# The mixer's order of work: later copy-outs, earlier turnings and query parts, one tile moved

**Profiler page.** How to read it: one execution, slowest core, us unless ns; L and a number is a source line. 1 busy time by engine, 2 the same in 40 slices (tenths; PEclk the granted TensorE clock), 3 DMA queues, 4 the chain that set the end, 5 groups by cost and what they waited for, 6 DMA issues and landing times.

```text
span 730.3 us, 10484 instructions
## 1 busy us (share of the span) xinstructions
PE 680.1 (93%) x3585; PEld 559.6 (77%) x3585; DVE 440.6 (60%) x901; ACT 374.1 (51%) x633; POOL 123.3 (17%) x155
## 2 busy tenths in 40 slices
PE   2999999999999999999999999999999999999970
PEld 2767878866768888888878788788888888887850
DVE  3547665631565655566545334443469999999945
ACT  6445555611244434445544222423437999998923
POOL 5650000000000000002121111222211221122130
PEclk9999999999999999999999999999999999999995
DMA  9696110154211031210213131444859999999295
GB/s 255 170 407 195 58 58 3 57 172 147 71 57 58 1 120 41 87 58 1 87 59 101 59 101 58 174 172 148 297 218 357 407 364 345 351 368 356 99 172 174
DMA packets 68214, 118.41 MB, mean 162 GB/s; under 512 B 10603, under 2 KB 44494, under 8 KB 68164
## 3 DMA queue, kind: packets, MB, share of 16 engines
q1 hardware_dynamic: 59392, 95.20, 38.1%
q0 software_dynamic: 8032, 20.42, 8.8%
q10 hardware_dynamic: 740, 2.15, 0.7%
HBM read 105.73 MB, written 19.92 MB: 172 GB/s over the span
## 4 chain that ended last, share of the span: by engine, by line
PE 83%; DVE 7%; DMA 4%; issue 3%; ACT 2%; POOL 0%; DVEq 0%; SPq 0%; POOLq 0%; ACTq 0%
PE bank L1872 21%; PE bank L1874 20%; PE bank L1873 20%; PE bank L2048 5%; PE bank L2036 3%; DMA x<-y_dram 3%; PE bank L2143 2%; PE bank L2234 2%; PE bank L2192 2%; DMA xm<-in_x 1%; PE bank L2020 1%; PE bank L2069 1%; DVE w_lo L1487 1%; PE bank L2021 1%; PE bank L2013 1%
## 5 line engine op out<-in xcount | busy, mean ns | idle before, releaser
L1872 PE MATMUL bank<-hT_hi,w_hi 128*128 128x512 f32 (+1 forms) x384 | 154.8, 403 | 2.0 <-DVE kT L1348 1.2
L1874 PE MATMUL bank<-hT_hi,w_lo 128*128 128x512 f32 (+1 forms) x384 | 150.3, 391 | 0.0
L1873 PE MATMUL bank<-hT_lo,w_hi 128*128 128x512 f32 (+1 forms) x384 | 150.0, 391 | 0.0
L1487 DVE TENSOR_TENSOR w_lo<-raw,w_hi 128x1024 fp32r<-128x1024 f32 (+2 forms) x68 | 81.4, 1198 | 104.4 <-ACT w_hi L1078 104.1
L1872 PEld LDWEIGHTS bank<-hT_hi,w_hi 128*128 128x128 f32 (+1 forms) x384 | 71.7, 187 | 18.4 <-issue 2.6
L1078 ACT ACTIVATE w_hi<-raw 128x1024 fp32r<-128x1024 f32 (+2 forms) x68 | 67.2, 990 | 33.4 <-PE bank L1874 26.7
L1874 PEld LDWEIGHTS bank<-hT_hi,w_lo 128*128 128x128 f32 (+1 forms) x384 | 71.5, 186 | 16.4
L1873 PEld LDWEIGHTS bank<-hT_lo,w_hi 128*128 128x128 f32 (+1 forms) x384 | 71.7, 187 | 14.1
L1110 ACT ACTIVATE prob<-prob,negmax 128x128 f32<-128x128 f32 (+1 forms) x80 | 44.9, 561 | 69.1 <-DVE negmax L1446 68.6
L1446 DVE CUSTOM_DVE_ANT_0 prob<-bank,master 128x128 f32<-128x128 f32 (+1 forms) x80 | 39.0, 489 | 47.0 <-PE bank L2014 21.9
L864 POOL TENSOR_SCALAR master<-dist 128x512 f32<-128x512 f32 x10 | 14.9, 1492 | 284.2 <-DVE negmax L1446 284.1
(11 more groups left out here) (344 smaller groups left out, 1409.9 us busy)
## 6 DMA issues: line engine op xcount, KB each, us to landing
raw<-in_w_in SPq DMA_DIRECT2D x18, 1024.0 KB, 5.9
raw<-in_w_in SPq DMA_DIRECT2D x11, 512.0 KB, 5.5
raw_c<-in_w_exp_down SPq DMA_DIRECT2D x10, 512.0 KB, 7.8
raw<-in_w_exp_gate SPq DMA_DIRECT2D x9, 512.0 KB, 6.1
raw<-in_w_exp_up SPq DMA_DIRECT2D x9, 512.0 KB, 12.2
y_dram<-zeros POOLq DMA_DIRECT2D x16, 256.0 KB, 7.5
over_dram<-zeros POOLq DMA_DIRECT2D x16, 256.0 KB, 10.9
raw<-in_cmp_w SPq DMA_DIRECT2D x4, 1024.0 KB, 5.7
```

What stands on the lines that cost most here:

```text
L1487: dve.tensor_tensor(piece_split(w_lo, a), piece_raw(a), piece_split(w_hi, a).bitcast(F32), ALU.subtract).then_inc(lo_done, 1)
L1872: pe.matmul(out_, a_hi, b_hi, start=start, stop=False)
L1873: pe.matmul(out_, a_hi, b_lo, start=False, stop=False)
L1874: return pe.matmul(out_, a_lo, b_hi, start=False, stop=stop)
```

**Starting point.**

- median of three runs: 732.26 us
- profiled execution: 732.05 us, span 730.3 us
- granted TensorE clock, mean: 0.985
- TensorE matmul, busy: 680.1 us (93%)
- VectorE, busy: 440.6 us (60%)
- ScalarE, busy: 374.1 us (51%)
- share of TensorE in the chain that ended last: 83%

**Task.**

```python
h = rmsnorm(x)
proj = h @ w_in + b_in            # fq fk fv | forget | nq kc vc ks vs kw vw | gate | mq mk mv | merge
o_fox  = forgetting_attention(fq, fk, fv, f_forget)         # 6 heads of 64, blocks of 128 queries
k_cmp, v_cmp = compress(kc), compress(vc)                   # 31 blocks: gelu(block @ w1 + b1) @ w2
o_nsa  = g0 * o_compressed + g1 * o_selected + g2 * o_window # 4 heads
o_moba = block_sparse_attention(mq, mk, mv)                 # 6 heads
gate   = sigmoid(merge_logit)                               # 3 x 1024 channels
merged = gate0*(o_fox @ w_br_fox) + gate1*(o_nsa @ w_br_nsa) + gate2*(o_moba @ w_br_moba)
x = x + merged @ w_out
x = x + hier_moe(rmsnorm(x))      # top group of 4, then 2 of its 4 experts
return rmsnorm(x)
```

**Modification.** It keeps every product and every copy and changes only their order. In TensorE's list: `QS` items, and `OT` items of all pairs but the last of the forgetting and of the block-sparse mixer, are held and put just ahead of the next tile (`before_tile`); those last pairs still stand behind the next tile. Before, an `OT` of the forgetting mixer stood behind the next tile, and one of the other two after the next unit's `PV`. Ahead of the forget gate's item `SM` one more piece is split. Two tiles instead of one stand behind `CS`. The output products begin with the token blocks 2 and 3 and wait for the two projection banks only when they come to blocks 0 and 1. In the list of ScalarE and VectorE, the copy-outs of all input tiles with attention work behind them (before: only those of keys) stand just ahead of the next tile's, or of their own `VT`, and the `NL` item goes with them.

```diff
--- before.py
+++ after.py
@@ -59,6 +59,7 @@
 FIRST_M = 1
 TR_LAG, PV_LAG = 2, 4
 BR_CHUNKS = (3, 2, 3)
+LATE_KINDS = ("fq", "fk", "fv", "nq", "cc", "ss", "sw", "mq", "mk", "mv")
 
 SMALL_GATES = 7
 
@@ -136,7 +137,7 @@
     n_first_tiles = 7
     n_units, n_fox = len(units), FOX_H * NB
 
-    after_tile, after_unit = [], []
+    after_tile, before_tile = [], []
 
     def split_to(end):
         nonlocal split
@@ -147,6 +148,7 @@
     def tile(p):
 
         nonlocal tiles
+        flush(before_tile)
         split_to(tiles + NSPLIT)
         tiles += 1
         kind = pieces[p]["kind"]
@@ -162,6 +164,8 @@
             seq.extend(("RT", i) for i in range(NB))
         if kind == "o" and pieces[p]["j"] == 7:
             seq.append(("XR", 0))
+        if after_tile and after_tile[0][0] == "SM":
+            split_to(tiles + NSPLIT)
         flush(after_tile)
         if kind in ("fv", "mv", "ss", "sw"):
             after_tile.append(("VT", p))
@@ -178,11 +182,10 @@
 
     def finish(u):
         seq.append(("PV", u))
-        flush(after_unit)
         kind, h, i = units[u]
         if h % 2 == 1 and i == NB - 1 and kind in "fwm":
-            late = kind == "f" or (kind == "m" and h == MOBA_H - 1)
-            (after_tile if late else after_unit).append(("OT", ("fwm".index(kind), h // 2)))
+            late = (kind, h) in (("f", FOX_H - 1), ("m", MOBA_H - 1))
+            (after_tile if late else before_tile).append(("OT", ("fwm".index(kind), h // 2)))
 
     def unit(u, first):
 
@@ -211,7 +213,7 @@
     for u in range(n_fox):
         unit(u, 0)
         if u % NB == 0 and 1 <= u // NB < FOX_H - 1:
-            seq.append(("QS", u // NB + 1))
+            before_tile.append(("QS", u // NB + 1))
         if u % 3 == 0 and u < n_fox - 3:
             tile(p)
             p += 1
@@ -223,16 +225,16 @@
         p += 1
     for stage in ("CB", "CH0", "CH1", "CX", "CK", "CS", "CT", "CO"):
         seq.append((stage, 0))
-        if stage != "CO":
+        for _ in range({"CS": 2, "CO": 0}.get(stage, 1)):
             tile(p)
             p += 1
     flush(after_tile)
-    first, fill = p, len(pieces) - 8 - 13 - p
+    first, fill = p, len(pieces) - 8 - 12 - p
     for n, u in enumerate(range(n_fox, n_units)):
         unit(u, n_fox)
         moba = u - (n_units - MOBA_H * NB)
         if moba % NB == 0 and -NB <= moba < (MOBA_H - 1) * NB:
-            seq.append(("QS", FOX_H + moba // NB + 1))
+            before_tile.append(("QS", FOX_H + moba // NB + 1))
         while p < first + (n + 1) * fill // (n_units - n_fox):
             tile(p)
             p += 1
@@ -245,19 +247,26 @@
     return seq
 
 
-def keys_later(seq, pieces):
-
-    out_, held = [], None
+def copies_later(seq, pieces):
+
+    out_, held = [], []
     for n, it in enumerate(seq):
         kind, a = it
-        if held is not None and kind == "T":
-            out_.append(held)
-            held = None
-        if kind == "T" and pieces[a]["kind"] in ("fk", "mk", "ss", "sw") and any(
-                k in ("QK", "TR") for k, _ in seq[n:seq.index(("T", a + 1))]):
-            held = it
-            continue
-        out_.append(it)
+        if held and it == ("VT", held[0][1]):
+            out_.extend(held)
+            held = []
+        if kind == "T":
+            out_.extend(held)
+            held = []
+            after = seq[n + 1:seq.index(("T", a + 1))] if ("T", a + 1) in seq else []
+            if pieces[a]["kind"] not in LATE_KINDS or not any(k in ("QK", "TR") for k, _ in after):
+                out_.append(it)
+                continue
+            held = [it]
+        elif kind == "NL":
+            held.append(it)
+        else:
+            out_.append(it)
     return out_
 
 
@@ -267,7 +276,7 @@
     loads, pieces = weight_stream()
     units = attention_units()
     seq = mixer_order(pieces, units)
-    side_seq = keys_later(seq, pieces)
+    side_seq = copies_later(seq, pieces)
     n_pieces, n_units, n_fox = len(pieces), len(units), FOX_H * NB
 
 
@@ -1906,15 +1915,14 @@
                 wh, wl = piece_split(w_hi, p), piece_split(w_lo, p)
                 if pc["kind"] == "o":
                     half, k0 = pc["j"] // 4, 2 * (pc["j"] % 4)
-                    if pc["j"] == 0:
-                        for d in range(2):
-                            wait_proj_emptied(pe, "y", 3 * KC // 2 - 1, d)
                     last = k0 == KC - 2
                     for n, (kk, i) in enumerate([(kk, i) for i in range(NB) for kk in range(2)] if last else [
-                            (kk, i) for kk in range(2) for i in range(NB)]):
+                            (kk, i) for kk in range(2) for i in (2, 3, 0, 1)]):
                         k, t = k0 + kk, slice(P * i, P * i + P)
                         if half == 0:
                             pe.wait_ge(m_split, k + 1)
+                        if pc["j"] == 0 and kk == 0 and i < 2:
+                            wait_proj_emptied(pe, "y", 3 * KC // 2 - 1, i)
                         ins = three(bank[4 * half + i][:, :], hT_hi[:, k, t], hT_lo[:, k, t], wh[:, kk, :],
                                     wl[:, kk, :], k == 0, k == KC - 1)
                         if pc["j"] == 6:
```

**Estimate beforehand.** TensorE was taken to set the pace, with only 11.9 us idle between 50 and 500 us. Gains of 7.1 us less 1.9 us for new waits gave net 5.2 us, 732.3 to 727.1 us, range 722.5 to 732.0 us.

**Effect.** New time over old: 1.0073, so slower.

The changed kernel takes 739.5 us, the median of 22 runs (734.31 to 741.59), against 732.78 us of the kernel before in as many runs: a ratio of 1.0073, interval 1.0056 to 1.0091. It is 6.7 us slower. The profiled execution took 741.45 us.

The account below looks back on a forecast made before the run.

Parts of the forecast that it names:

- The second tile (24 matmuls) behind the compressed scores: Between compressed scores and the turning of their probabilities: 9.4 us of matmuls hide all 2.4 us waited for ScalarE's exponential.
- Turnings ahead of a tile: Turnings of probabilities wait 2.0 us for a turned pair's low part; turning the pair before a tile regains 1.7 us.
- Late copy-outs leave VectorE free: Held query and value copy-outs free VectorE and ScalarE for scores between tiles; 1.5 of 5.3 us in short waits regained.
- Output products in the free banks and the key copy-out: Projections wait 1.2 us for a key copy-out, 1.0 us for the last gated product; 1.5 us of both regained.
- 1.9 us for new waits: Set against the gains: copy-outs start up to one attention unit later, while the next value turning and tile need their bank.
- the clock at full speed: Between 50 and 500 us TensorE was taken as busy 438.1 of 450.0 us at the full granted clock.
- The strongest way to the slower side: In-order VectorE delays TensorE 0.4 us at 24 tiles: 9.6 us lost, 4 won, 738 us; slower by over 0.5%: 0.07.

**Why the prediction was wrong.**

The prediction was 727.1 us, 5.2 us less; measured were 739.5 us, 6.7 us more. The main cause is the second tile behind the compressed scores, which moved every later attention unit by one tile; the turnings (`OT`) placed just behind a pair's last values made it worse. With that tile alone taken back, and everything else of the change kept, the kernel took 729.4 us: 10.1 us less than the full change, and 0.36% less than the kernel before (interval 0.14% to 0.59%). With two tiles there but one fewer earlier in the compressed branch, so that no later unit moved, it took 732.0 us (the kernel before took 732.5 us beside it), 7.5 us less than the full change: the displacement is the larger part. And the cost depends on the turnings: with all of them in their old places, but for one that a branch product reads at once, the second tile costs 4.0 us (731.1 to 735.1 us); with the new places it costs 10.1 us (729.4 to 739.5 us), and alone in the kernel before 2.3 us.

How the time divides is seen from each run's span and mean granted clock. Span times clock is the span at full clock, span times (1 - clock) what the clock took; medians of the runs (for the kernel before, of 25 runs; the idle time is of one profiled execution each):

| kernel | time us | at full clock | lost to the clock | TensorE idle, 50 to 500 us |
|---|---|---|---|---|
| before | 732.8 | 719.7 | 11.0 | 11.9 |
| full change | 739.5 | 721.6 | 16.2 | 14.5 |
| full change, but one tile behind the scores | 729.4 | 716.9 | 10.5 | 10.0 |
| full change, but turnings in their old places | 735.1 | 719.6 | 14.3 | 12.9 |
| full change, but one tile and the old turnings | 731.1 | 716.9 | 12.4 | 10.2 |
| full change, but the old list of copy-outs (4 runs) | 739.3 | 723.2 | 14.7 | 16.7 |
| full change, but no tile between the two hidden-layer products, so nothing displaced | 732.0 | 718.0 | 12.8 | 11.3 |
| kernel before with the second tile alone | 734.9 | 722.0 | 11.0 | 14.5 |

- **The second tile (24 matmuls) behind the compressed scores would hide all of the 2.4 us wait for the exponential.** This step failed first: 2.4 us were counted, and nothing came. That wait went, and the product of the key means, which stands just ahead, waited 2.4 us for the key sums. The chain of waits of the changed kernel:

```profile
196.84 0.70 DVE shared L1574
...
199.01 0.64 ACT shared L1143
...
201.11 0.96 DVE w_lo L1496
...
202.36 0.75 DVE kT L1357
...
203.91 0.76 DVE kpart L1388 x2
...
205.24 0.15 DVE ksum L1397
...
205.43 0.59 PE bank L2124 x2
```

  VectorE works in order through the softmax, the split of weights, the key copy-out and the sums, 8.6 us from the end of the scores. TensorE had work for 6.2 of them. The prediction gave the second tile 24 x 391 ns = 9.4 us, 4.0 us more than it lasts, which would have covered the missing 2.4 us as well. But 391 ns is the duration of one matmul, and they overlap. The timeline of the changed kernel (start and duration in us), first at full clock and then at half:

```profile
59.22 0.39 PE L1881 MATMUL bank<-hT_hi,w_hi 128*128 128x512 f32 x1
...
59.90 0.39 PE L1881 MATMUL bank<-hT_hi,w_hi 128*128 128x512 f32 x1
...
63.80 0.63 PE L1881 MATMUL bank<-hT_hi,w_hi 128*128 128x512 f32 x1
...
65.08 0.63 PE L1881 MATMUL bank<-hT_hi,w_hi 128*128 128x512 f32 x1
```

  Three matmuls lie between two such starts, 0.68 us, so a tile takes 8 x 0.68 = 5.4 us. With two tiles behind the scores and nothing displaced, the same wait of 2.4 us was there. The Trainium skill, "TensorE: Matmul & The Clock Gate", section "Wait — 56ns, not 53.3ns?", gives start-to-start distances of 215.7 ns at 2.4 GHz and 426.7 ns at 1.2 GHz for 512 columns; this trace is near both, with 0.68 / 3 = 0.227 us and 1.28 / 3 = 0.427 us.

- **Nothing was said of what the second tile displaces.** It was treated as a local edit, and it moved every later unit by one tile. Two turnings came to stand just ahead of the branch products that read them (waits of 1.5 and 1.6 us), and one came behind a branch tile, which lasts 2.9 us where a gate tile lasts 5.6 us, so that VectorE was still at the split of the next weights and then had to take out the gated products (wait 2.6 us). With one tile again these waits are 0, 0 and 0.5 us. The second tile alone, put into the kernel before, brought the first two waits and gave idle time of 14.5 us and 734.9 us.

- **Turnings ahead of a tile bring back 1.7 us.** The 2.0 us wait for a turned pair went as forecast, but with the old places of the turnings only 0.6 us of it came back, so most of it is won by the rest of the change; and in the displaced order waits for the values to turn came for it. With the old places the kernel took 735.1 us instead of 739.5 us with two tiles, and 731.1 instead of 729.4 us with one, which the runs don't separate. So this part loses 4.4 us in the displaced order and gains nothing that can be seen in the other.

- **Late copy-outs leave VectorE free, 1.5 us.** The direction was right and the size near: without them idle time was 16.7 instead of 14.5 us, 2.2 us more, which the time of four runs doesn't show (739.3 and 739.5 us).

- **Output products in the free banks and the key copy-out, 1.5 us.** The wait for the bank (1.0 us) went, and the wait for the low parts of the merged values rose from 0.3 to 1.5 us in its place. The key copy-out's wait rose from 1.2 to 1.7 us. Nothing came back. In all six traces with the early split of a weight piece it is 1.7 us, in the two without it 1.2 us. These six share other parts of the change as well, and the split alone was not tried, so the cause stays open.

- **1.9 us for new waits, and the clock at full speed.** The new waits add up to 2.4 + 3.0 + 3.2 + 0.8 + 0.7 + 0.2 = 10.3 us, and two old ones grew by 1.7 us: 12.0 us where 1.9 us were set, against 10.0 us that went (2.4, 2.0, 1.4, 1.1, 1.0, 1.0, 0.5, 0.4 and 0.2). The rest of the 2.6 us more of idle time lies in short gaps and rounding. Besides, a wait was priced at its own length, with nothing for the clock. In the full change the clock takes 16.2 instead of 11.0 us of a run, some 5 us more, which is most of the 6.7 us; only 1.9 us are at full clock. Runs of the full change at a mean clock of 0.982 to 0.985 took 734.3 to 737.0 us, those at 0.975 to 0.980 took 738.0 to 741.6 us.

- **The strongest way to the slower side** (0.4 us lost at each of 24 tiles, 738 us) had nearly the time and not the mechanism: the losses sit in a few places, and most of the lost time is the clock's.

What stays open is why the second tile alone loses nothing to the clock (11.0 us) and the full change does. It lacks two waits that the full change has, the longer one near 61 us and the one for `obuf`; the first is followed by a drop in five of the six traces that have it, the second in both. Which of the two counts for more wasn't measured.

**What to carry to other kernels.**

A tile put in to hide one wait moves all that is woven behind it: after such an edit, list for each product that reads a fresh result what now stands between the two, and what the copying engine has to do first. Price a stretch of matmuls by the distance of their starts, not by the sum of their durations, and follow the in-order engine's chain past the wait that you hide. Where TensorE is nearly always busy, as here (93%), shorten the longest waits first, since one of about 2 us can cost its length again through the clock.

**What the runs showed of the hardware.**

In the eight profiled executions TensorE was idle between 50 and 500 us for 1.7, 2.4 or 2.6 us at a time in 16 places. At 13 of them its clock went to 1.2 GHz for 3.4 us, from 0.6 us before the end of the wait to 1.2 us behind it. Four executions have two waits of 0.8 and 1.5 us near 335 us with 0.7 us of work between them, and in one, the full change, the clock fell there too. None of the other waits, up to 1.65 us, had a drop. The wait of 2.4 us behind the compressed scores (for the exponential or for the key sums) came with a drop in six kernels and not in the kernel before, nor with two tiles and nothing displaced. The Trainium skill, "TensorE: Matmul & The Clock Gate", section "Part 1: The HAM clock gate", says that the number of slowed matmuls at the start of one kernel varies from run to run. Here the mean clock of one kernel varies too, from 0.975 to 0.985 over the 22 runs of the changed kernel.

A drop also came without idle time. Two windows of the kernel before (the first number is the width, then busy time and instructions of TensorE, its weight loads, VectorE, ScalarE and GpSimd, then the granted clock, the share of DMA and GB/s):

```profile
476.00:527.00 51.00, 51.00 (x275) 43.60 (x274) 19.59 (x31) 16.51 (x30) 14.86 (x27) 1.00 0.57 206
527.00:531.00 4.00, 4.00 (x12) 3.21 (x12) 3.47 (x15) 3.52 (x5) 0.00 (x0) 0.57 0.92 353
```

TensorE was busy for all of 51 us, and the clock fell all the same. Just before, from 524.2 us on, it ran 24 short router products of 20 columns (2.75 us) and then 256-column products on zeros. Six of the eight executions show this drop, near 530 us; what sets it off was not tested.
